# Experts stage: second column half of a slot's result kept in the gathered-row buffer

## The diff under test

The first half still goes to `y`, the second half goes to the first 512 columns of `xg`. By then the rows in `xg` have been turned. `copy_out` of half 0 waits for all scatters of the slots before, that of half 1 for no scatter. The gather in slot s (which fetches the rows of slot s+1) waits for the scatters of slot s-1 before it. VectorE's copy of the lists `pick` and `dest`, which waits for the same scatters, moves from unit 4 to unit 8 of the sixteen.

```diff
--- before.py
+++ after.py
@@ -1449,6 +1449,7 @@
         up = [sb(f"up{r}", [P, SLOT]) for r in range(2)]
         actT = sb("actT", [P, 2, NF, SLOT], F32R)
         y = sb("y", [P, ST, HALF])
+        results = (y, xg[:, :, 0:HALF])
         bgu, bias = sb("bgu", [P, E, 2 * FF // P]), sb("bias", [P, 2 * FF // P])
         ring = [ps(f"ring{b}", [P, SLOT]) for b in range(BANKS)]
         psY = [ps(f"y{j}", [P, HALF]) for j in range(ST)]
@@ -1545,6 +1546,8 @@
 
                 tiles = tile_count(width)
                 pool.wait_ge(idx_ready, s + 1)
+                if not isinstance(s, int):
+                    pool.wait_ge(y_out, OPEN_DMA + 32 * ST * (s - 1))
                 pool.sem_inc(gather_go, 1)
                 for j in range(tiles):
                     g.indirect_dma_start(
@@ -1562,7 +1565,7 @@
                     g.indirect_dma_start(
                         out=scratch["h"].rearrange("r (h c) -> (r h) c", h=2),
                         out_offset=bass.IndirectOffsetOnAxis(ap=dest[:, j, half:half + 1], axis=0),
-                        in_=y[:, j, :], in_offset=None, compute_op=ALU.add).then_inc(y_out, 16 if j < tiles - 1 else 16 * (ST - tiles + 1))
+                        in_=results[half][:, j, :], in_offset=None, compute_op=ALU.add).then_inc(y_out, 16 if j < tiles - 1 else 16 * (ST - tiles + 1))
 
             def shares(s, tiles):
 
@@ -1740,11 +1743,11 @@
             def copy_out(s, dh, width):
                 tiles = tile_count(width)
                 act.wait_ge(down_done, 2 * DUNITS * s + DUNITS * (dh + 1))
-                act.wait_ge(y_out, OPEN_DMA + 16 * ST * (2 * s + dh))
                 if dh == 0:
+                    act.wait_ge(y_out, OPEN_DMA + 32 * ST * s)
                     act.wait_ge(share_in, 16 * ST * s + 16 * ST)
                 for j in reversed(range(tiles)):
-                    nc.scalar.mul(y[:, j, :], psY[j][:], share[:, j:j + 1]).then_inc(y_free, ST - tiles + 1 if j == tiles - 1 else 1)
+                    nc.scalar.mul(results[dh][:, j, :], psY[j][:], share[:, j:j + 1]).then_inc(y_free, ST - tiles + 1 if j == tiles - 1 else 1)
 
             def before_turn(s, width):
                 for n in range(GATED):
@@ -1850,7 +1853,7 @@
                     if n == 2:
                         dve.wait_ge(x_in, 16 * ST * s + 16 * ST)
                         list_tokens(s + 1)
-                    if n == 4:
+                    if n == 8:
                         dve.wait_ge(y_out, OPEN_DMA + 32 * ST * s)
                         dve.wait_ge(share_in, 16 * ST * s)
                         v.tensor_copy(pick[:], keep["picks"][:, bass.ds(ST * s, ST)]).then_inc(pick_ready, 1)
```

## What the kernel has to compute

```python
def _moe(xn, w_router, b_router, w_gate_up, b_gate_up, w_down, b_down):
    ...
    top_val, top_idx = lax.top_k(logits, TOP_K)
    gates = jax.nn.softmax(top_val, axis=-1)
    ...
    xs = xf[tok]
    hgu = lax.ragged_dot(xs, w_gate_up, group_sizes) + b_gate_up[e_sorted]
    gate = jnp.minimum(hgu[:, :D_FF], SWIGLU_LIMIT)
    up = jnp.clip(hgu[:, D_FF:], -SWIGLU_LIMIT, SWIGLU_LIMIT)
    act = (up + 1) * (gate * jax.nn.sigmoid(gate * SWIGLU_ALPHA))
    y = lax.ragged_dot(act, w_down, group_sizes) + b_down[e_sorted]
    y = y * gate_sorted[:, None].astype(y.dtype)
    out = jnp.zeros((t, d), y.dtype).at[tok].add(y)
```

## The kernel as it stood

| What | Value |
|---|---|
| Time, median of three runs | 4226.36 us (4225.08 to 4228.39) |
| Profiled execution, its own time / its span | 4231.79 us / 4229.9 us |
| TensorE busy over the whole span | 3811.4 us (90%) |
| TensorE, stretch 1500 to 1800 us | busy 294.16 of 300.00 us, granted clock 1.00 |
| TensorE, stretch 1800 to 2100 us | busy 297.44 of 300.00 us, granted clock 1.00 |
| TensorE, stretch 3000 to 3300 us | busy 287.56 of 300.00 us, granted clock 0.99 |
| `copy_out` (L1747) | 162 operations, 101.0 us, mean 689 ns |
| Scatters (L1562) | 162 DMAs, 5.5 us from issue to landing (median) |
| VectorE idle before L1856, ended by a scatter | 1.0 us, once |
| GpSimd idle before the gathers (L1550) in the stage | 15.5 us, 60 times, issue; 2.1 us, 7 times, VectorE |

### One profiled run, no edit

One profiled execution on the slowest core, in us unless ns is written; L12 is line 12 of the kernel. 1 busy time (PEld: TensorE's weight loads), 2 busy tenths in 40 slices (PEclk: granted clock), 3 DMA queues, 4 the chain that ended last, 5 costly groups with the idle time before them and its releaser, 6 DMA issues. The chain is left out here.

```text
span 4229.9 us, 73184 instructions
## 1 busy us (share of the span) xinstructions
PE 3811.4 (90%) x21660; PEld 3344.2 (79%) x21661; DVE 2725.7 (64%) x5822; ACT 1881.6 (44%) x3489; POOL 1686.2 (40%) x1163
## 2 busy tenths in 40 slices
PE   7997988874995799999999999999999999999975
PEld 6875877774784798988988899888898989898861
DVE  7776646666996565766675566777667555557644
ACT  3222335553330345555453445565555434446543
POOL 0000133664452334544443444454444344445433
PEclk9998999997996899999999999999999999999985
DMA  3112112224440456666573656766667535657654
GB/s 121 50 40 88 45 34 59 64 74 138 162 151 32 162 166 189 208 194 189 167 234 109 191 163 179 221 209 195 193 179 231 155 114 162 172 152 223 187 131 149
DMA packets 474726, 621.96 MB, mean 147 GB/s; under 512 B 70017, under 2 KB 337026, under 8 KB 474338
## 3 DMA queue, kind: packets, MB, share of 16 engines
q1 hardware_dynamic: 420546, 495.09, 36.2%
q0 software_dynamic: 37664, 85.26, 9.7%
q10 hardware_dynamic: 16128, 38.15, 2.3%
HBM read 529.40 MB, written 89.03 MB: 146 GB/s over the span
## 5 line engine op out<-in xcount | busy, mean ns | idle before, releaser
L1638 PE MATMUL ex_ps_ring<-ex_xT,ex_wg 128*128 128x320 f32 (+5 forms) x4096 | 1203.1, 294 | 0.0
L1648 PE MATMUL ex_ps_y<-ex_wd,ex_actT 128*128 128x512 f32 x3888 | 951.5, 401 | 53.6 <-ACT ex_y L1747 36.6
L1636 PE MATMUL ex_ps_ring<-ex_xT,ex_wg 128*128 128x320 f32 (+2 forms) x3840 | 923.4, 326 | 9.8 <-issue 9.8
L1648 PEld LDWEIGHTS ex_ps_y<-ex_wd,ex_actT 128*128 128x128 f32 x3888 | 725.9, 190 | 229.1 <-ACT ex_y L1747 44.6
L1638 PEld LDWEIGHTS ex_ps_ring<-ex_xT,ex_wg 128*128 128x128 f32 x4096 | 775.4, 189 | 12.2
L1798 DVE TENSOR_TENSOR ex_wg<-ex_raw,ex_wg 128x1024 fp32r<-128x1024 f32 x516 | 653.9, 1267 | 165.1 <-ACT ex_wg L1690 97.6
L1636 PEld LDWEIGHTS ex_ps_ring<-ex_xT,ex_wg 128*128 128x128 f32 x3840 | 665.9, 188 | 34.1 <-issue 10.2
L1633 PE MATMUL ex_ps_ring<-ex_xT,ex_wg 128*128 128x384 f32 (+2 forms) x2176 | 683.2, 374 | 3.0 <-DVE ex_wg L1798 1.2
L1562 POOL DMA_INDIRECT hidden<-ex_y,ex_dest x162 | 268.4, 1657 | 887.5 <-ACT ex_y L1747 844.3
L1690 ACT CAST ex_wg<-ex_raw 128x1024 fp32r<-128x1024 f32 x384 | 401.1, 1044 | 344.7 <-PE ex_ps_ring L1638 344.5
L1585 POOL TENSOR_TENSOR ex_up<-ex_gate,ex_up 128x256 f32<-128x256 f32 (+2 forms) x256 | 414.3, 1621 | 282.4 <-DVE ex_up L1841 282.4
(11 more groups left out here) (265 smaller groups left out, 5226.2 us busy)
## 6 DMA issues: line engine op xcount, KB each, us to landing
ex_raw<-in_w_gate_up SPq DMA_DIRECT2D x258, 1024.0 KB, 5.7
ex_raw<-in_w_down SPq DMA_DIRECT2D x128, 1024.0 KB, 4.9
branches<-at_o ACTq DMA_DIRECT2D x48, 264.0 KB, 2.1
mi_rows<-branches SPq DMA_DIRECT2D x16, 792.0 KB, 6.2
at_v<-values SPq DMA_DIRECT2D x48, 256.0 KB, 3.0
ga_x<-in_x SPq DMA_DIRECT2D x16, 512.0 KB, 3.3
ro_x<-in_x SPq DMA_DIRECT2D x16, 512.0 KB, 3.3
mi_x<-in_x SPq DMA_DIRECT2D x16, 512.0 KB, 3.3
```

The costliest lines, as they stand in the source:

```text
L1636: pe.matmul(ring[i][:, 0:width], hi, xT[:, b, k, 0:width], start=(first and b == 0), stop=False)
L1638: ins = pe.matmul(ring[i][:, 0:width], lo, xT[:, 0, k, 0:width], start=False, stop=last)
L1648: ins = pe.matmul(psY[j][:], actT[:, a, FU * fp + f, j * P:(j + 1) * P], wD[fp][:, b, f, :], start=(fp == 0 and m == 0), stop=(fp == DUNIT ...
```

## Expected

TensorE was taken to bound the experts stage, busy 96 to 99 per cent of the time where the change acts. At most 1 us saved there gave 4226.4 - 1 = 4225.4 us, range 4220 to 4231 us.

## Measured

The edit hardly moved the run time (-0.18%).

The changed kernel took 4219.28 us (median of 18 runs, 4212.76 to 4225.16), the kernel before 4226.28 us (median of 18 runs, 4220.56 to 4230.67). The ratio is 0.9982, with a 95% interval of 0.9976 to 0.9989: faster by 0.18%, about 7 us. The forecast was 4225.4 us with a range of 4220 to 4231 us. The profiled execution after took 4217.29 us, its span is 4215.5 us.

A forecast was written before the change was run, and what follows sets the result against it.

The forecast's parts named there:

- The second copy's wait for the scatter: Experts stage, second half's copy: last in 12 slots; removal saves ScalarE about 6 us, TensorE at most 1 us.
- the 36.6 us of TensorE's waits: Start of the second half: 31 waits for ScalarE's copy of the first half, about 1.2 us each, unchanged.
- The move of the lists: VectorE's lists at unit 8: removes its single 1.0 us wait, leaves shares half a slot before they are read.
- The new wait ahead of the gather: Before the gather: met long before, since two pairs of units lie between.
- The strongest way to the other side: GpSimd's later fetch of shares delays last activations 0.5 us in 32 slots: 4242 us; slower by over 0.2%: 0.06.

## Afterwards

### Why the prediction was wrong, and what the gain was

**Outcome and main cause.** The change made the kernel 7 us faster (4226.28 to 4219.28 us, ratio 0.9976 to 0.9989); 1 us had been forecast. The buffer that gives the change its name is not where the gain was found: with it alone the kernel took 4224.94 us against 4225.65 us (ratio 0.9988 to 1.0007). It was the place of VectorE's three list operations that decided: with the whole change but the lists at unit 12 in place of 8, the kernel took 4226.81 us (ratio 0.9990 to 1.0009), and all of the gain was gone. What shows in the traces is a side effect of moving them. It shifts VectorE against GpSimd. In four two-tile slots that are followed by another two-tile slot (8, 14, 16 and 21, counted from 0) GpSimd's last two products then take 0.78 and 0.73 us instead of 1.59 us each. ScalarE's last activation is ready about 1 us sooner. In slot 8, read step by step, its almost unbroken run of 10.1 us of splits and casts ends sooner by as much, and so does the copy of the first half, for which TensorE waits. In these four slots the copy starts 0.90, 1.39, 0.87 and 0.92 us sooner behind the last matmul of its half, 4.1 us in sum.

**The account.** The stage became 6.1 us shorter (2682.3 us against a mean of 2688.4 us in two traces of before). Time at half clock in it went from 17.1 and 20.5 us to 13.7 us; half of such time is lost, so this is (18.8 - 13.7) / 2 = 2.6 us. As the two traces of before differ by 1.7 us in this by themselves, it may be chance in part. The other 3.5 us are the shorter pauses, 5.7 or 5.0 us less in TensorE's waits for the first copies (36.6 and 35.9 to 30.9 us), less what other waits and the gate phases (from a slot's first gate matmul to its first down matmul) took back, such as issue waits that went from 11.6 to 16.3 us. The 7 us of the timed runs lie within their error of these 6.1 us.

How the 7 us divide between the two parts of the change could not be settled by time: the lists' move alone gave 4221.19 us, ratio 0.9985 to 1.0003. In its trace the first copies were 3.1 to 3.8 us less late in sum over all slots than before, and 5.1 to 5.8 us in that of the whole change. Most of the 2 us between them is not the buffer's work: 1.3 us are slot 22, where in the trace of the whole change a stretch at half clock made TensorE late for the copy (the half with its pause took 18.00 us, against 17.70 us before). What is left, 0.7 us, is too little to tell from chance with one trace of each kernel.

**Point by point.**

- The second copy's wait for the scatter was said to be nearly all the length of the half itself, to cost ScalarE about 6 us in all and TensorE at most 1 us: right as far as the runs resolve it. Beyond the 0.53 us (0.43 us after) of a copy on time the second copies were late by 6.8 us in sum before and 2.0 us after, TensorE simply became the one waited for, and with the buffer alone the time was the same within its interval.
- The copy of the first half keeps its wait for the scatters, so the change was said to leave the 36.6 us of TensorE's waits alone: this is the step that failed. They fell to 30.9 us. It took a wait that names ScalarE's copy for a matter of what the copy waits for. In the slots with the long pauses the copy waited for nothing: ScalarE was behind. The mean of 1.2 us for each wait also hid these slots, as four of the 31 waits (slots 8, 16, 21 and 31) make up 13.9 us. What sets the pause is the whole chain before it on three engines, and the change touched that chain through VectorE.
- The move of the lists was counted as 1.0 us of waiting taken away, once, and nothing to TensorE: wrong with it. That wait is gone, but 1.06 us of work, moved by four units on an engine that runs in step with GpSimd, decided which of the two had to wait at the end of the slot.
- The new wait ahead of the gather was said to be met long before: right, no gather's wait ended on a scatter.
- The strongest way to the other side, later shares delaying the last activations by 0.5 us in each of 32 slots: it did not come. The gate phases summed to 1650.6 us after, against 1649.9 and 1650.8 us in the two traces of before.
- The range, 4220 to 4231 us, left 5 us on the fast side. Single runs of the kernel before spread over 10 us, and TensorE's clock alone moved the stage by 1.7 us between its two traces.

**What the pause depends on.** The runs decide this against the simpler idea that unit 4 is a bad place and any later one good. With the lists at unit 12 the products were long again, the pause in slot 8 was 4.23 us and the time 4226.81 us, as before the change. With about 1.2 us of useless reductions by VectorE at unit 8 of the old kernel the products became short and the pause fell from 3.65 to 2.75 us, and with the same reductions at unit 4 of the changed kernel it stayed at 2.75 us. The old kernel with them was still slower, 4234.91 us, as VectorE's added time also lengthened the gate phases of the short slots.

The flip is a trade and no plain gain. In six short two-tile slots that are followed by a three-tile slot the change made the last products long (1.5 to 3.2 us in sum), the other way round from the four slots above. The copy was hardly later there for it (1.6 to 1.9 us behind the last matmul before, 1.8 to 1.9 us after, slot 22 left out), and the gate phases summed to 1650.6 us, as before. The change gained because its short products fell in the slots in which TensorE's pause depends on them. That the slots before a three-tile slot are not of this kind is what the traces show; why was not tested.

The Trainium skill, "SBUF — State Buffer", section "Who interferes with whom", states that a VectorE instruction with two SBUF inputs contends with a GpSimd instruction that reads SBUF, and that the order of issue decides which of the two is blocked. This case's trace agrees: both splits and products read two SBUF tiles, a product that starts 0.2 us behind a split takes 1.59 us and the split 1.22 us, and a split that starts 0.1 us behind a product and overlaps the next one too takes 2.44 us, and the two products 1.47 us together.

**The clock.** Most long pauses have a stretch at half clock beside them, 1.2 instead of 2.4 GHz. The time from TensorE's restart to the end of slot 8, before (columns: window and length in us, busy time of PE, PEld, DVE, ACT and POOL, then the granted clock, the DMA share and GB/s):

```profile
2138.20:2151.10 12.90, 12.87 (x49) 10.28 (x50) 4.04 (x5) 1.98 (x3) 3.71 (x2) 0.87 1.06 315
```

and after:

```profile
2128.60:2139.80 11.20, 11.20 (x48) 9.14 (x49) 3.99 (x5) 1.96 (x3) 3.71 (x2) 1.00 1.09 313
```

and with the lists at unit 12:

```profile
2112.70:2130.30 17.60, 13.37 (x65) 10.84 (x66) 15.08 (x19) 14.35 (x21) 5.07 (x4) 0.93 0.58 189
2130.30:2143.40 13.10, 13.10 (x48) 10.50 (x49) 3.78 (x5) 1.74 (x3) 3.71 (x2) 0.83 1.03 303
```

The same matmuls took 12.9 us at 0.87, 11.2 us at 1.00 and 13.1 us at 0.83. A pause of 3.65 us thus cost 5.4 us in this slot, and one of 4.23 us cost more. It isn't a fixed price: after a pause of 2.75 us the clock stayed at 1.00 in the kernel after and fell to 0.87 in the old kernel with useless work at unit 8. Nor does it need a long pause: in slot 22 of the kernel after it fell when TensorE had been busy for 11.62 of the 13.08 us before, with no pause over 1 us among them. The Trainium skill, "TensorE: Matmul & The Clock Gate", Part 1, says that the gate between half and full rate follows how busy TensorE has been recently; the granted clock here agrees in that it fell in the down projections alone, where TensorE pauses, and never in a gate phase of the stage.

### What to carry to other kernels

A wait that names an engine's operation says who was late, not why: before calling it untouched, follow that engine back to its last idle moment and see which engine ended it, since a change anywhere on that chain moves the wait. Where VectorE and GpSimd both read two SBUF tiles all the time, moving even 1 us of work can flip which of them waits for the other at the point that matters; such a gain must be measured, and it can be lost by the next small edit (the lists at unit 12 lost all of it). Time a change's parts one by one, as the part with the name may not be the part with the gain.

### What was not expected of the hardware

- The meeting of VectorE and GpSimd has two clean patterns, with nothing between them: GpSimd's last two products sum to about 1.5 or 3.2 us in all twelve two-tile slots with the shortest gate phases, in all eight traces. (The two before them also show a third pattern, 0.78 and 1.78 us.)
- The granted clock fell to half for 3.41 us (once or twice in a row), mostly beside TensorE's pauses of 2 to 5 us, and each such stretch cost 1.7 us: as many as 9 in the stage with the longest pauses (lists at unit 12), 3 to 6 in the two traces of before, after, and the kernels with one part alone. Of the 6.1 us by which the stage became shorter with the change, 2.6 us are such stretches, perhaps in part by chance.
- A fall of the clock can look like a gain. In five slots of the eight traces (slot 3 in one, 22 in three, 29 in one) it came ahead of the copy, and TensorE's pause there was 0.34 to 0.56 us where it is about 1.6 us otherwise, because TensorE itself was late.
- With the lists at unit 12 the gate phases were 8 us shorter in sum, and the kernel was no faster. Short products together with such gate phases were not tried.
